# Even layer of a four-part decoder trunk: local and memory query/gate projections, and the output projection, as seven block products for eight

### What is the reference?

```python
def even_layer(h, mem_n, pos, table, w_in, q_norm, kv_norm, w_uq, w_ukv, sinks, w_mem_kv, w_out):
    (c_q, c_kv, k_rope, g_mla, q_swa, k_swa, v_swa, g_swa,
     q_mem, g_mem) = split_cols(h @ w_in, EVEN_SPLITS)          # h: 1024 tokens x 1024
    o_mla = mla_attention(...) * jax.nn.silu(g_mla)             # 512 wide
    o_swa = banded_attention(q_swa, k_swa, v_swa, ..., SWA_WINDOW, sinks) * jax.nn.silu(g_swa)   # 8 heads x 64
    o_mem = memory_attention(q_mem, mem_n, w_mem_kv) * jax.nn.silu(g_mem)                        # 4 heads x 128
    return jnp.concatenate([o_mla, o_swa, o_mem], axis=-1) @ w_out                               # 1536 -> 1024

h = rms_norm(x, norm_pre[l]); ...; x = x + rms_norm(y, norm_post[l])
```

### Which lines change?

With A = [[A11, A12], [A21, A22]] and B likewise, A·B is made with seven products of blocks and sums of blocks ahead of and behind them (the order of sums is that of `output_by_sevens`).

In the local stage a block is half the features (4 tiles) by query or gate columns on the one side, and half the features by 512 tokens on the other. So query and gate of a pair, both halves, are one group of seven jobs of 4 matmuls, where there were four jobs of 8. Seven such groups are made: memory pairs 0 to 3 and local pairs 1 to 3. Sums of the weights are made on VectorE behind earlier products (those of the first group in part on GpSimd), sums of `hT` on VectorE at the stage's start and behind the first group's products; VectorE adds each product to the partial results, and the gate's tanh and multiply come in a step of their own. The copy of the local keys for the second head moves from GpSimd in the stage ahead to ScalarE at this stage's start, and the first weights of the even output projection are loaded when all jobs are done, not at the stage's start; seven of the twelve tiles are in that first part, where there were six.

In the output stage row tiles 0 and 1 stay as they were, and tiles 2 to 7 are three groups of seven products of 6 matmuls.

```diff
+    def block_sums(nc_engine, lo_hi, sums):
+
+        (a11, a12), (a21, a22) = lo_hi
+        s1, s2, s4 = sums
+        return (lambda: nc_engine.tensor_tensor(s1, a21, a22, ALU.add), lambda: nc_engine.tensor_tensor(s2, s1, a11, ALU.subtract),
+                lambda: nc_engine.tensor_tensor(a21, a11, a21, ALU.subtract), lambda: nc_engine.tensor_tensor(s4, a12, s2, ALU.subtract))
...
+    def block_jobs(name, i, first_job, lo_hi, sums, right, query, gate, scale, tmp, after):
+
+
+
+        (a11, a12), (a21, a22) = lo_hi
+        s1, s2, s4 = sums
+        b11, b21, b22, t1, t2, t3, t4 = right
+        (q0, q1), (g0, g1) = query, gate
...
+        plain = lambda dst, src, last=False: lambda bank: nc.vector.scalar_tensor_tensor(out=dst, in0=PS[:, bank, :], scalar=scale, in1=src,
+                                                                                         op0=ALU.mult, op1=ALU.add)
...
+        def emit(a, b):
+            return lambda bank, m: nc.tensor.matmul(PS[:, bank, :], a[:, m, :], b[:, m, :], start=m == 0, stop=m == KT // 2 - 1)
+        steps = [
+            dict(emit=emit(a11, b11), act=lambda bank: nc.scalar.activation(q1, PS[:, bank, :], ACT.Copy, scale=scale), act_us=0.65),
+            dict(emit=emit(s2, t2), dve=with_sums(plain(g1, q1), *after[0])),
+            dict(emit=emit(s1, t1), dve=with_sums(plain(g0, g1), *after[1])),
+            dict(emit=emit(s4, b22), dve=with_sums(plain(q0, g0), *after[2])),
+            dict(emit=emit(a12, b21), dve=with_sums(plain(q1, q1), *after[3])),
+            dict(emit=emit(a21, t3), dve=with_sums(pair_of(plain(g0, g0), plain(g1, g1)), *after[4]), act2=tanh(g0, 0), dve2=gated(g0, 0), gate_half=0),
+            dict(emit=emit(a22, t4), dve=with_sums(plain(g1, g1), *after[5]), act2=tanh(g1, 1), dve2=gated(g1, 1), gate_half=1)]
+        for n, job in enumerate(steps):
+            job.update(name=f"{name}{n}", role=name, i=i, c=n, mm=KT // 2, us=WIDE_US, not_before=0)
+            if n:
+                job["dve_us"] = 0.72 * (1 + (n == 5) + len(after[n - 1]))
+        steps[1]["copied_by"] = first_job
...
+    def even_output_by_sevens(tag, tiles, row_runs, post_gain, x_src, out_dst, next_gain, wo, queue, right, left_sums, also_load, tail):
...
+                for t in range(2):
+                    for k in range(tiles):
+                        if t == 0:
+                            pe.wait_ge(wo_in[k], 16 * len(row_runs(k)))
+                        for c in range(2):
+                            ins = nc.tensor.matmul(PS[:, 2 * t + c, :], oT[:, k, t * P:(t + 1) * P], wo(k)[:, c * HALF:(c + 1) * HALF],
+                                                   start=k == 0, stop=k == tiles - 1)
+                    ins.then_inc(y_done, 1)
+                transposes(0)
+
+                def block_product(n, a_of, b_of):
+                    if n >= 4:
+                        pe.wait_ge(*emptied(n - 4))
+                    for j in range(H):
+                        moving = b_of(j)
+                        ins = nc.tensor.matmul(like(PS[:, bank(n), :], moving), a_of(j), moving, start=j == 0, stop=j == H - 1)
+                    ins.then_inc(product, 1)
+
+                for p in range(1, 4):
+                    a, b, n = 2 * p, 2 * p + 1, 7 * (p - 1)
+                    s1, s2, s4 = left_sums[p - 1]
+                    if p == 1:
+                        pe.wait_ge(scaled, 1)
+                    block_product(n, lambda j: left(a, 0)[:, j, :], lambda j: wo(j)[:, lo])
+                    pe.wait_ge(left_done, 4 * (p - 1) + 2)
+                    if p == 1:
+                        pe.wait_ge(right_done, H)
+                    block_product(n + 1, lambda j: s2[:, j, :], lambda j: T2[j])
+                    transposes(b - 2)
+                    if p == 1:
+                        pe.wait_ge(scaled, 2)
+                    block_product(n + 2, lambda j: s1[:, j, :], lambda j: T1[j])
+                    pe.wait_ge(left_done, 4 * p)
+                    block_product(n + 3, lambda j: s4[j], lambda j: wo(H + j)[:, hi])
+                    block_product(n + 4, lambda j: left(a, 1)[:, j, :], lambda j: wo(H + j)[:, lo])
+                    if p == 1:
+                        pe.wait_ge(far_done, H)
+                    block_product(n + 5, lambda j: left(b, 0)[:, j, :], lambda j: wo(j)[:, hi])
+                    if p == 1:
+                        pe.wait_ge(far_done, 2 * H)
+                    block_product(n + 6, lambda j: left(b, 1)[:, j, :], lambda j: T4[j])
+                    transposes(a)
...
+                pe.wait_ge(hev_act, QB // 2)
+                pe.wait_ge(hev_dve, QB // 2)
+                pe.wait_ge(*emptied(17))
+                tail(pe, 1)
+                transposes(QB - 1)
+                pe.wait_ge(*emptied(20))
+                tail(pe, 0)
...
+                pool.wait_ge(right_done, H)
+                pool.wait_ge(y_done, 2)
+                for j in range(H):
+                    nc.gpsimd.tensor_tensor(wo(j)[:, hi], wo(H + j)[:, hi], wo(j)[:, hi], ALU.subtract).then_inc(far_done, 1)
...
+                for n in range(4):
+                    row_sum(n, 1)
+                    dve.drain()
+                for j in range(H):
+                    dve.wait_ge(wo_in[j], 16 * len(row_runs(j)))
+                    nc.vector.tensor_tensor(T1[j], like(wo(j)[:, hi], T1[j]), like(wo(j)[:, lo], T1[j]), ALU.subtract)
+                dve.drain()
+                for j in range(H):
+                    dve.wait_ge(wo_in[H + j], 16 * len(row_runs(H + j)))
+                    nc.vector.tensor_tensor(T2[j], like(wo(H + j)[:, hi], T2[j]), like(T1[j], T2[j]), ALU.subtract).then_inc(right_done, 1)
+                dve.wait_ge(g_in, 16)
...
+                    add_product(1, y_b[:, lo], y_a[:, lo]).then_inc(summed, 1)
+                    dve.drain()
+                    copy(b - 2)
+                    add_product(2, y_b[:, hi], y_b[:, lo]).then_inc(summed, 1)
+                    dve.drain()
+                    add_product(3, y_a[:, hi], y_b[:, hi]).then_inc(summed, 1)
+                    if p < 3:
+                        row_sum(0, p + 1)
+                    add_product(4, y_a[:, lo], y_a[:, lo]).then_inc(summed, 1)
+                    if p < 3:
+                        dve.drain()
+                        row_sum(1, p + 1)
+                    finish(a, y_a)
+                    add_product(5, y_b[:, hi], y_b[:, hi])
+                    add_product(5, y_b[:, lo], y_b[:, lo]).then_inc(summed, 1)
+                    if p < 3:
+                        row_sum(2, p + 1)
+                        row_sum(3, p + 1)
+                    dve.wait_ge(part_sq, p)
+                    nc.vector.tensor_scalar(part[:, b:b + 1], part[:, b:b + 1], 1.0 / D, EPS, ALU.mult, ALU.add)
+                    dve.drain()
+                    add_product(6, y_b[:, lo], y_b[:, lo]).then_inc(summed, 1)
+                    finish(b, y_b, part[:, b:b + 1])
+                    copy(a)
...
-        nc.gpsimd.memset(swk_of[1][0:HD, :], 0.0)
-        nc.gpsimd.tensor_copy(swk_of[1][HD:P, :], swk[HD:P, :])
-        nc.gpsimd.drain()
-        return nc.gpsimd.memset(swk[HD:P, :], 0.0)
+        pool.drain().then_inc(key_part_read, 1)
...
+        first = block_sums(nc.gpsimd, left_of(3, 1), left_sums)
+        first[0]()
+        pool.drain()
+        first[1]()
+        return pool.drain().then_inc(left_made, 1)
+
+    def keys_in_two(act):
+        nc.scalar.activation(swk_two[HD:P, :], swk[HD:P, :], ACT.Copy)
+        nc.scalar.activation(swk_two[0:HD, :], swk[0:HD, :], ACT.Copy, scale=0.0)
+        act.drain()
+        nc.scalar.activation(swk[HD:P, :], swk_two[HD:P, :], ACT.Copy, scale=0.0).then_inc(keys_two, 1)
+
+    def right_sums(dve):
+        for j in range(H):
+            nc.vector.tensor_tensor(right_1[:, j, :], hT_12[:, j, :], hT_11[:, j, :], ALU.subtract)
+            dve.drain()
+            nc.vector.tensor_tensor(right_2[:, j, :], hT_22[:, j, :], right_1[:, j, :], ALU.subtract).then_inc(right_made, 1)
...
-    swa_loads = dict(gate_s=paired_loads(we, E_GSWA, wsl[:, 0]), q_s=paired_loads(we, E_QSWA, wsl[:, 2]),
-                     q_m=plain_loads(we, E_QMEM, wsl[:, 3]), gate_m=plain_loads(we, E_GMEM, swa_gate_m))
-    swa_roles = weight_roles("swa", swa_loads)
+    swa_mem["q_ap"] = lambda u: [(mem_q1[u["i"] % 2] if u["c"] else q_mem)[:, (u["qb"] % 4) * P:(u["qb"] % 4 + 1) * P]]
+    swa_mem["o_scale"] = {i: -0.5 * P ** 0.5 for i in range(PAIRS)}
+    swa_roles = weight_roles("swa", dict(gate_s=paired_loads(we, E_GSWA, wsl[:, 0]), q_s=paired_loads(we, E_QSWA, wsl[:, 2])))
+    both_loads = lambda one, two: lambda i: one(i) + two(i)
+    pair_roles = weight_roles("swa", dict(pair_m=both_loads(plain_loads(we, E_GMEM, wsl[:, 1]), plain_loads(we, E_QMEM, wsl[:, 3])),
+                                          pair_s=both_loads(paired_loads(we, E_GSWA, wsl[:, 0]), paired_loads(we, E_QSWA, wsl[:, 2]))))
+
+    def first_pair(sp):
```

(128 more changed lines are left out.)

223 lines of the change are left out of this document (201 added, 22 removed).

### What does the profiler show before the change?

The page is one execution under the profiler, slowest core; times in us unless marked ns, Lnnn a source line. Parts: engine busy times, 40 slices in busy tenths (PEclk is TensorE's granted clock), DMA queues, the critical chain, the costliest instruction groups (busy, mean ns, idle before and its releaser), DMA issues. The chain is left out here.

```text
span 1628.6 us, 21441 instructions
## 1 busy us (share of the span) xinstructions
PE 1577.5 (97%) x7512; PEld 948.4 (58%) x7512; DVE 578.6 (36%) x1742; ACT 585.5 (36%) x1570; POOL 522.7 (32%) x498
## 2 busy tenths in 40 slices
PE   6999999999999999999999999999999999999997
PEld 5665556555555555544444487667667667667443
DVE  3453645443122222212222301134444344444634
ACT  4132445443333333311112112245546445455211
POOL 0012435344332322320000200255656556556400
PEclk9999999999999999999999999999999999999999
DMA  8512110000501010042110821210010010100322
GB/s 241 140 65 39 23 24 4 21 1 1 130 13 40 14 40 14 1 137 83 52 52 26 215 63 55 63 27 14 1 40 14 1 38 17 27 14 1 130 78 78
DMA packets 110436, 82.98 MB, mean 51 GB/s; under 512 B 51392, under 2 KB 99648, under 8 KB 109920
## 3 DMA queue, kind: packets, MB, share of 16 engines
q1 hardware_dynamic: 107776, 71.82, 16.1%
q0 software_dynamic: 2384, 9.08, 2.0%
q10 hardware_dynamic: 144, 0.49, 0.1%
HBM read 68.27 MB, written 11.01 MB: 49 GB/s over the span
## 5 line engine op out<-in xcount | busy, mean ns | idle before, releaser
L763 PE MATMUL PS<-hT,w_slots 128*128 128x512 f32 x864 | 409.5, 595 | 4.8 <-DVE queries L1977 1.8
L998 POOL TENSOR_SCALAR work_odd<-work_odd 128x64 f32<-128x64 f32 (+8 forms) x224 | 260.1, 1174 | 202.3 <-DVE work_odd L1066 169.8
L998 POOL TENSOR_SCALAR work<-work 128x256 f32<-128x256 f32 (+7 forms) x160 | 196.0, 1226 | 339.9 <-DVE work L1063 339.7
L763 PEld LDWEIGHTS PS<-hT,w_slots 128*128 128x128 f32 x864 | 148.9, 191 | 110.1 <-issue 108.7
L1045 DVE CUSTOM_DVE_ANT_0 PS<-PS,work_odd 128x64 f32<-128x64 f32 (+4 forms) x192 | 105.3, 558 | 188.5 <-PE PS L903 178.9
L959 ACT ACTIVATE work<-PS 128x256 f32<-128x256 f32 (+3 forms) x192 | 80.4, 432 | 252.8 <-PE PS L931 252.4
L1147 PE MATMUL PS<-work,oT 128*128 128x512 f32 x384 | 166.0, 592 | 0.7 <-PEq L830 0.7
L959 ACT ACTIVATE work_odd<-PS 128x384 f32<-128x384 f32 (+3 forms) x228 | 99.5, 461 | 177.7 <-PE PS L931 176.7
L903 PE MATMUL PS<-keys,queries 128*128 128x512 f32 (+4 forms) x512 | 139.5, 395 | 0.0
L968 ACT ACTIVATE work_odd<-PS,work_odd 128x64 f32<-128x64 f32 (+8 forms) x224 | 123.5, 556 | 29.7 <-DVE work_odd L1045 27.9
L1147 PEld LDWEIGHTS PS<-work,oT 128*128 128x128 f32 x384 | 72.4, 190 | 89.3 <-issue 89.3
(11 more groups left out here) (274 smaller groups left out, 1959.5 us busy)
## 6 DMA issues: line engine op xcount, KB each, us to landing
w_slots<-w_mem_kv SPq DMA_DIRECT2D x16, 512.0 KB, 4.1
w_slots<-w_in_odd SPq DMA_DIRECT2D x13, 512.0 KB, 4.0
work<-x SPq DMA_DIRECT2D x8, 512.0 KB, 8.9
w_slots<-w_in_even SPq DMA_DIRECT2D x8, 512.0 KB, 4.2
w_slots<-w_in_even SPq DMA_DIRECT2D x16, 256.0 KB, 3.9
work<-w_out_even SPq DMA_DIRECT2D x8, 512.0 KB, 6.2
work_odd<-x SPq DMA_DIRECT2D x8, 512.0 KB, 4.5
x_scratch<-work_odd SPq DMA_DIRECT2D x8, 512.0 KB, 2.9
```

Of the source, the lines that this page charges most:

```text
L763: return nc.tensor.matmul(PS[:, bank, :], w[:, m, :], hT[:, m, cut], start=m == 0, stop=m == KT - 1)
L998: ins = nc.gpsimd.tensor_scalar(cut, cut, coef[:, p["col"]:p["col"] + 1], None, ALU.mult)
```

### How long did it take before?

| what | us |
|---|---|
| time, median of 3 runs | 1634.01 (1631.46 to 1635.05) |
| the profiled execution's own time | 1630.37 |
| its span in the profile | 1628.6 |
| TensorE (PE) busy | 1577.5 (97%), 7512 instructions |
| VectorE (DVE) busy | 578.6 (36%) |
| ScalarE (ACT) busy | 585.5 (36%) |
| GpSimd (POOL) busy | 522.7 (32%) |
| mean granted TensorE clock | 0.994 |
| first and last matmul record of the even output stage (L1147) begin | 714.0, 883.7 |

### Faster or slower?

The edit saved 1.8% of the run time.

The changed kernel takes 1604.3 us (median of 4 runs, 1601.3 to 1605.5), the kernel before beside it 1632.7 us (1630.3 to 1635.1). The ratio is 0.9823, 95% interval 0.9802 to 0.9845: 28.4 us less, 1.8% faster.

The account below looks back on a forecast made before the run. The prediction took TensorE to bound the kernel where the change acts: 46 matmuls (92 records) fewer save 39.8 us, 8 us stay exposed, so 1634.0 - 39.8 + 8 = 1602 us, 8 times in 10 between 1595 and 1613.

Parts of the forecast that it names:

- the start: Local stage's start: eight input differences (5.5 us) and the keys' copy stand ahead of the second product, some 3.5 us exposed.
- the late load of weights: Output weights' tiles take 6.2 us each to land and are wanted from the output stage's start on: 1.5 us exposed.
- a matmul taken out is worth its whole slot: Both stages: TensorE bounds, so each matmul removed saves 0.865 us; 24.2 us in the local stage, 15.6 in the output stage.
- the forecast of a dense stage: Odd output stage: products leave TensorE every 3.43 us, VectorE waits 2.75 us for each; the sevens run dense there.
- GpSimd's 12 differences: Even output stage: at 1.74 us each they take 21 us, less than the 26 us of five products ahead of their use.
- busier VectorE and banks: Local stage: banks that turn over every 4 matmuls behind a busier VectorE leave 3 us exposed.
- under half: Local stage: seven groups add some 53 us of VectorE work over about 290 us, from a quarter to under half busy.
- The strongest way to the other side: TensorE waits out 70 products' additions and 28 local weight sums, 68 us; kernel ends at 1662; slower given 0.04.

### Why was the prediction right, and where its terms were off?

The cause of the 28.4 us is the 46 matmuls that are gone. TensorE bounds both stages, and a 128x512 float32 matmul is two records of 0.429 us: 92 records, 39.5 us. The trace lost exactly 92 records (7512 to 7420). Not all of it came: with the clock at its full level the output stage shrank by 15.4 us and the local stage by 11.5, together 26.9, and 12.5 us were given back in the local stage. That the medians differ by 28.4 is within the spread of runs: against another seven runs of the kernel before (median 1630.4 us) the difference is 26.1. The forecast of 1602 us, in a range of 1595 to 1613, rested on this count and held at 1604.3.

That it came so close has some luck in it. The forecast gave back 8 us where 12.5 were given back: one of its terms was too small (the start), one too large (the late load of weights), and one was missing (where the jobs can stand). Its own sum with the measured terms is 1634.0 - 39.5 + 12.5 = 1607.0 us, still inside the range. Point by point:

- That a matmul taken out is worth its whole slot held fully in the output stage: 187.6 us before, 172.2 us with the new output stage behind the old local stage, 15.4 us for 36 records of 0.429. TensorE waited neither for the differences on GpSimd nor for the additions of the products; the forecast of a dense stage held, and with it that GpSimd's 12 differences would be in time (put at 21 us, from 1.74 us each in the odd stage; they took 16.2 us, from 748.1 us on).
- In the local stage that held only by half: 296.4 us before, 284.9 with the change at full clock, 11.5 of the 24.0 us of 56 records. The terms set aside for it (3.5 for the start, 3 for busier VectorE and banks, 1.5 for the weights) were together too small: 12.5 us were given back there, not 8.
- The start, eight differences of the normed input on VectorE and the copy of the keys ahead of the second product, was put at 3.5 us; the sums of the input cost 5.5, of which 4.2 at the start. With all of them left out the stage took 279.4 us instead of 284.9. The copy of the keys held up nothing; what the second product waited for first, 0.88 us, were two sums of weights on GpSimd, which the forecast left out. The term counted the differences at 0.69 us each. The first took that, the second and third took 1.63 and 1.75 us while GpSimd made its two sums (418.5 to 422.0 us), the other five 0.77 to 0.79, and the last ended at 426.6, 9 us into the stage. The Trainium skill, "GPSIMD Engine Reference", section Specifications, says that GpSimd shares its SBUF interfaces with VectorE and contends with its instructions that have two SBUF inputs. The trace agrees: the differences have two, and only the two that began beside GpSimd's long sums took more than twice their time. In fact each of the seven differences behind the first began while a GpSimd instruction ran, and each ended 0.54 to 0.55 us after that one had ended (420.90 after 420.35, 422.58 after 422.03, 423.44 after 422.89, up to 426.55 after 426.00), as if it had waited for it. That it waited is read from these times and was not tested.
- A busier VectorE, with banks that turn over every 4 matmuls, was put at 3 us. With the weight sums left out too, in the same order of work, the stage took 276.3 us: 3.1 us for these sums. The term was meant for the banks and the additions of products as well, which no run separates, so it is partly chance that the two numbers meet. The share of VectorE was forecast at "under half" and is 22.68 of 50 us in the middle of the stage.
- What the forecast lacked is the place of the jobs. Four of the seven products of a group must be done before the first half of the queries is used, a fifth before the second half, a sixth before the first half's output is gated, and only the seventh, 4 matmuls, may come later. Before, four independent jobs of 8 each had their own due date, and two of them belonged to the second half. So in the eight score steps ahead of the last four there were 8 records of jobs where there had been 26, and these steps' own part took 11.5 us instead of 9.1. With the last group put back to four plain jobs there were 30 records, the steps' own part was 9.6, and the stage took 286.2 us with 3.4 us of matmuls more, where 288.3 would be the sum. 3.9 us of the stage's loss stand behind neither kind of sum; about 2 of them lie in these steps, and the rest was not taken apart. The forecast put this cost at nothing.
- The late load of the output weights was put at 1.5 us and cost nothing: behind the old local stage, with six tiles loaded early, the new output stage took 172.2 us, and behind the new one, with seven loaded at its end and the clock at its full level, 172.3. The last four score steps, beside which the load runs, took 12.0 us with it and 12.1 without.
- The forecast had no term for the clock. In the profiled run of the changed kernel the granted clock fell to 0.50 about the seam of the two stages, which cost the output stage 2.6 us (174.9 against 172.3) and the local stage 1.3 (286.2 against 284.9). The same local stage with the old output stage kept 1.00 there.
- The strongest way to the other side, that TensorE waits out every addition and sum (68 us), did not come near: the sums of input and weights together cost 8.6 us, and TensorE, with all the additions still there, stayed 49.35 of 50 us busy in the middle of the local stage.

### What carries over to other kernels?

Where one engine bounds a stage, count its slots and price what is removed at the slot of a dense stretch; here that was exact in the output stage. Then ask of the new work not only what it costs but when it is due: block products tie four results together, so their sums stand in front of the first use, and jobs that used to fill the gaps at the end of a pipeline are gone by then. What might make such a change better, and was not tried, is to move the input's sums into the stage before, and to leave more jobs with late due dates for the end; the one group put back here gained no time by itself, as it brought 3.4 us of matmuls and gave back 2.1.

### What was not expected of the hardware?

One thing was that seven of VectorE's eight differences at the start of the local stage ended 0.54 to 0.55 us behind the GpSimd instruction that ran when they began. The other was the clock. The granted clock falls to half in short stretches, and their share differs from run to run of the same program. Four runs of the changed kernel took 1605.5, 1604.9, 1603.7 and 1601.3 us at mean clocks of 0.992, 0.992, 0.994 and 0.995; seven runs of the kernel before took 1626.7 us at 0.996 up to 1633.8 us at 0.991. So much of the spread of these kernels, 0.3 to 0.4%, goes with the clock, though not all: two of the seven had 0.996 and took 1626.7 and 1630.6 us. A difference of 2 us between two profiles is first to be looked for in the granted clock. In the stretch of the fall, 696 to 702 us, TensorE was busy for about two thirds of the time, but equally little activity left the clock at 1.00 with the same local stage in another kernel, and with added matmuls in the gaps two runs of four still had a mean clock of 0.990. What decides it was not settled. The Trainium skill, "TensorE: Matmul & The Clock Gate", section "Part 1: The HAM clock gate", says that the clock is set by how busy the array has been recently, and that one kernel can start with a different number of matmuls at the lower clock from run to run. The runs here agree that the clock varies between runs of one kernel, in mean from 0.990 to 0.996 with the added matmuls; they do not decide what makes it fall.
